# GLA scores as 64 by 64 blocks, with the joining block written into its place

### What does this kernel compute?

```python
def step(s, blk):
    qb, kb, vb, gb = blk
    b = jnp.cumsum(gb, axis=2)
    b_last = b[:, :, -1:, :]
    q_dec = qb * jnp.exp(b)
    att = jnp.where(tri, jnp.einsum('bhtd,bhsd->bhts', q_dec, kb * jnp.exp(-b)), 0.0)
    o = jnp.einsum('bhts,bhsv->bhtv', att, vb) + jnp.einsum('bhtd,bhdv->bhtv', q_dec, s)
    s_new = (jnp.exp(b_last[:, :, 0, :])[..., None] * s
             + jnp.einsum('bhsd,bhsv->bhdv', kb * jnp.exp(b_last - b), vb))
    return s_new, o
```

### Which lines change?

The scores are made as six 64 by 64 blocks, each written straight into its place in the two 128 by 128 score tiles: two diagonal blocks for each direction, then the joining blocks. The mask gets ones where the joining blocks are, once, ahead of the first tile, and the two copies of the joining block and a drain go.

```diff
         def scores_pe(pe, h, p):
-            b, s = psum[4], slice(p * P, (p + 1) * P)
             if p == 0:
                 pe.wait_ge(G["zl"], 2 * h + 2)
                 wait(pe, G["o_ln"], h)
             wait(pe, G["att_d"], 4 * h + p)
+
+            def block(d, rows, cols, keys):
+
+                out = psum[4][rows * GC:(rows + 1) * GC, d * P + cols * GC:d * P + (cols + 1) * GC]
+                at = p * P + cols * GC
+                return pe.matmul(out, keys, qd[h % 2][:, d, at:at + GC], start=True, stop=True)
+
             for d in range(2):
-                pe.matmul(b[:, d * P:(d + 1) * P], ki[h % 2][:, d, s], qd[h % 2][:, d, s], start=True, stop=True)
+                for a in range(2):
+                    block(d, a, a, ki[h % 2][:, d, p * P + a * GC:p * P + (a + 1) * GC])
             for d in range(2):
-                at = p * P + (1 - d) * GC
-                mm = pe.matmul(b[d * GC:(d + 1) * GC, 2 * P + d * GC:2 * P + (d + 1) * GC], kdf[h % 2][:, d, p, :],
-                               qd[h % 2][:, d, at:at + GC], start=True, stop=True)
+                mm = block(d, d, 1 - d, kdf[h % 2][:, d, p, :])
             mm.then_inc(G["att_p"], 1)
 
         def att_dve(dve, h, p):
@@
             for d in range(2):
                 dve.copy_predicated(am[:, d, :], mask[d], b[:, d * P:(d + 1) * P])
-            dve.drain()
-            for d in range(2):
-                dve.tensor_copy(am[d * GC:(d + 1) * GC, d, (1 - d) * GC:(2 - d) * GC],
-                                b[d * GC:(d + 1) * GC, 2 * P + d * GC:2 * P + (d + 1) * GC])
             dve.drain()
             dve.tensor_tensor(atts[:, p, :], am[:, 0, :], am[:, 1, :], ALU.add).then_inc(G["att_d"], 1)
@@ gla_start_dve
             lo_part(dve, GLA0 + 5, 0)
+            for d in range(2):
+
+                dve.memset(masks[d * GC:(d + 1) * GC, d * P + (1 - d) * GC:d * P + (2 - d) * GC], 1.0)
+            dve.drain()
```

### Where does the old version spend its time?

One profiled execution on the slowest core, in us unless ns is written; L12 is line 12 of the kernel. 1 busy time (PEld: TensorE's weight loads), 2 busy tenths in 40 slices (PEclk: granted clock), 3 DMA queues, 4 the chain that ended last, 5 costly groups with the idle time before them and its releaser, 6 DMA issues.

```text
span 1780.6 us, 25055 instructions
## 1 busy us (share of the span) xinstructions
PE 1757.6 (99%) x8558; PEld 1453.6 (82%) x8558; DVE 1092.9 (61%) x1529; ACT 801.5 (45%) x1157; POOL 240.0 (13%) x312
## 2 busy tenths in 40 slices
PE   7999999999999999999999999999999999999998
PEld 5887888887888888888888888888998888888887
DVE  5687777775346666579855666686656653223343
ACT  4666666665322222365323534664434475125521
POOL 0111111110001110022111126121110200000011
PEclk8999999999999999999999999999999999999999
DMA  9334333332545553336665573111121333332232
GB/s 328 107 119 119 119 119 107 107 118 84 166 142 189 188 188 118 107 97 210 192 192 171 190 224 100 48 48 48 47 73 60 95 95 95 102 99 89 95 101 70
DMA packets 72129, 220.86 MB, mean 124 GB/s; under 512 B 9328, under 2 KB 19952, under 8 KB 72048
## 3 DMA queue, kind: packets, MB, share of 16 engines
q1 hardware_dynamic: 52704, 160.20, 28.5%
q0 software_dynamic: 17632, 56.83, 10.3%
q10 hardware_dynamic: 1712, 2.75, 0.4%
HBM read 217.52 MB, written 2.23 MB: 123 GB/s over the span
## 4 chain that ended last, share of the span: by engine, by line
PE 92%; DVE 3%; ACT 1%; DVEq 1%; issue 0%; ACTq 0%
PE bank L406 23%; PE bank L408 23%; PE bank L407 23%; PE bank L1210 3%; PE bank L1212 3%; PE bank L1211 3%; PE bank L437 1%; PE bank L438 1%; PE bank L439 1%; PE bank L1262 1%; PE bank L1261 1%; PE bank L1263 1%; PE bank L630 1%; PE bank L1493 1%; PE bank L634 1%; PE bank L1489 1%
## 5 line engine op out<-in xcount | busy, mean ns | idle before, releaser
L372 ACT ACTIVATE whi<-wraw 128x1024 fp32r<-128x1024 f32 x278 | 293.8, 1058 | 445.1 <-PE bank L408 341.1
L392 DVE TENSOR_TENSOR wlo<-wraw,whi 128x1024 fp32r<-128x1024 f32 x278 | 342.6, 1234 | 192.2 <-ACT whi L372 173.8
L406 PE MATMUL bank<-uhi,whi 128*128 128x512 f32 x1140 | 447.1, 392 | 0.0
L408 PE MATMUL bank<-uhi,wlo 128*128 128x512 f32 x1140 | 443.8, 389 | 0.0
L407 PE MATMUL bank<-ulo,whi 128*128 128x512 f32 x1140 | 443.6, 389 | 0.0
L406 PE MATMUL bank<-vhi,whi 128*128 128x512 f32 x648 | 253.1, 391 | 0.0
L408 PE MATMUL bank<-vhi,wlo 128*128 128x512 f32 x648 | 252.1, 389 | 0.0
L407 PE MATMUL bank<-vlo,whi 128*128 128x512 f32 x648 | 252.1, 389 | 0.0
L408 PEld LDWEIGHTS bank<-uhi,wlo 128*128 128x128 f32 x1140 | 214.0, 188 | 44.9
L407 PEld LDWEIGHTS bank<-ulo,whi 128*128 128x128 f32 x1140 | 214.1, 188 | 43.6
L406 PEld LDWEIGHTS bank<-uhi,whi 128*128 128x128 f32 x1140 | 214.1, 188 | 43.6
(11 more groups left out here) (413 smaller groups left out, 2419.8 us busy)
## 6 DMA issues: line engine op xcount, KB each, us to landing
wraw<-in_units SPq DMA_DIRECT2D x280, 512.0 KB, 3.5
aring<-in_ada POOLq DMA_DIRECT2D x160, 256.0 KB, 3.8
slab<-in_ada SPq DMA_DIRECT2D x32, 256.0 KB, 7.7
es<-decay_rows POOLq DMA_DIRECT2D x32, 256.0 KB, 3.9
eac<-decay_rows POOLq DMA_DIRECT2D x32, 128.0 KB, 2.8
x<-in_xT SPq DMA_DIRECT2D x4, 512.0 KB, 5.6
xr<-in_xT ACTq DMA_DIRECT2D x1, 2048.0 KB, 12.4
outT<-xr SPq DMA_DIRECT2D x12, 128.0 KB, 1.8
```

The costliest lines, as they stand in the source:

```text
L372: act.activation(whi[:, at % SLOTS, :], wraw[:, at % RAW, :], ACT.Copy).then_inc(w_hi, 1)
L392: dve.tensor_tensor(wlo[:, at % SLOTS, :], wraw[:, at % RAW, :], whi[:, at % SLOTS, :].bitcast(f32), ALU.subtract).then_inc(w_split, 1)
L406: pe.matmul(out, wh, rhs_hi(k), start=first and k == 0, stop=False)
L408: mm = pe.matmul(out, wl, rhs_hi(k), start=False, stop=last and k == KT - 1)
```

### How fast was the old version?

| | us |
|---|---|
| median of 3 runs | 1785.27 |
| lowest and highest | 1781.18, 1785.42 |
| the profiled execution, its own time | 1782.25 |
| its span in the trace | 1780.6 |
| PE busy | 1757.6 (99%) |
| PEld busy | 1453.6 (82%) |
| DVE busy | 1092.9 (61%) |
| ACT busy | 801.5 (45%) |

### What did the forecast say?

The prediction took TensorE to set the time in the GLA phase. From 1785.3 us it took 0.3 us for sixteen shorter score tiles and 0.4 us for waits on VectorE, giving 1784.6 us, range 1780.0 to 1789.5 us.

### Did it help?

About level: a run takes 0.31% less time than it did.

The changed kernel took 1777.03 us (median of 7 runs, 1775.05 to 1778.73) and the kernel before 1785.04 us (median of 7 runs, 1779.12 to 1785.42). The ratio is 0.9969 with a 95% interval of 0.9959 to 0.998, so the gain is 5.5 us, with 3.6 to 7.3 us as its bounds. The two spans in the traces are 1774.4 and 1780.6 us, 6.2 us apart.

The account below looks back on a forecast made before the run.

Parts of the forecast that it names:

- That TensorE bounds the kernel, and that the old tile cost 0.80 us: GLA phase: TensorE sets the time, waiting 0.4 us for VectorE; four wide matmul records 0.54 us plus four narrow 0.26 us.
- That a narrow record keeps the 0.065 us it had, so that twelve cost 0.78 us: Score tiles on TensorE: twelve narrow records cost 0.78 us, 0.02 us less a tile, 0.3 us less in sixteen.
- That the pace would hold where one narrow record follows another on the same half of the rows: Score tiles on TensorE: narrow records keep 0.065 us each, also where neighbours write the same half of the rows.
- That VectorE's relief is worth at most 0.4 us: VectorE loses 7.1 us of copies and sixteen drains, off the path; gives back at most TensorE's 0.4 us of waits.
- the scores' result 0.5 us earlier, which nobody waits for: Score tiles: the change puts the scores' result 0.5 us earlier, but nobody waits for it.
- The way to the slow side, in which a narrow block is bound by its own load of 0.134 us: Score tiles: load or half switch binds; tile 1.61 us, kernel 1798 us; chance 0.09 for slower by over 0.3%.
- The starting time of the sum, 1785.3 us: Whole kernel before the change: the 1785.3 us from which the forecast subtracted 0.3 and 0.4 us.

### Why was the prediction wrong?

The prediction was 1784.6 us, with a range from 1780.0 to 1789.5 us and 0.85 for a time within 0.3%. Measured were 1777.03 us against 1785.04 us, a ratio of 0.9969 (0.9959 to 0.998). The time lies below the range.

**The main cause.** The kernel is faster because TensorE, which sets the time, makes a score tile in 0.60 us in place of 0.80 us. Fifteen of the sixteen tiles gain this, 3.2 us together; behind the first, TensorE waits for ScalarE and gains nothing. The part of the trace with the score tiles went from 167.42 to 163.08 us, 4.3 us less. With the blocks made 64 by 64 on TensorE and VectorE's copies left in, a tile took 0.59 us and this part of the trace 2.64 us less. The rest, 1.1 us, are waits of TensorE for VectorE, nearly all in the first head: with the copies and the drain taken from VectorE alone, a tile cost 0.81 us as ever and this part was 1.08 us shorter.

**That TensorE bounds the kernel, and that the old tile cost 0.80 us:** right. TensorE was 99% busy before and after, and with only VectorE's copies taken out the tile still took 0.81 us.

**That a narrow record keeps the 0.065 us it had, so that twelve cost 0.78 us:** this is the step that failed. It expected 0.3 us from sixteen tiles; fifteen of them gave 3.2 us and the first none. The 0.065 us came from dividing the 0.26 us between the first of four narrow records and the next instruction by four. That distance holds something paid once a tile: after the change eight narrow records start within 0.28 us, 0.035 us each, and the last four have 0.22 us to the next instruction, 0.055 us each. Inside the group two records on different halves start together every 0.058 us, which is 0.029 us for one more record. The 0.54 us of the four wide records held a cost paid once too. Wide records start 0.11 us apart, but the switch to narrow ones came 0.21 us after the last of them, since the first narrow load starts only with its own matmul. After the change this switch lies at the tile's start, where the first narrow matmul comes 0.10 us late. The new tile is thus one switch of 0.10 us and 0.50 us for twelve records and the way out of the group, not 0.78 us.

**That the pace would hold where one narrow record follows another on the same half of the rows:** this nearly holds, at 0.057 us a record, but the change has hardly such a place. Its order changes the half at every block, where the prediction expected the same pace, and there it fails. With the same six blocks sorted by half, they took 0.67 us in place of 0.50 us, and the part of the trace with the score tiles grew by 2.58 us, of which 2.45 us lie in fifteen tiles, 0.16 us each. Two neighbours that write different halves overlap. The Trainium skill says so in TensorEngine Tiling (Array Packing), Key Properties: different tiles of the array can load and multiply in parallel. The traces agree, with 0.07 against 0.11 us a matmul. The same section of the Trainium skill says that a change of the tiling mode drains the engine. The 0.10 us at the switch fits this, though no record shows a drain as such. Of the 0.21 us that a tile gained, the alternation accounts for 0.16 us; the remaining 0.05 us were not taken apart further.

**That VectorE's relief is worth at most 0.4 us:** too small. The bound was the sum of two waits of the matmuls, 0.2 us each, and only one of them was on a state. But it is the weight loads that are held up first: before, two loads of the state waited 0.54 and 0.44 us for VectorE's update, and where a load cannot run ahead the matmul behind it comes late even if no wait is listed for the matmul. VectorE was behind mainly in the first head, and there the copies and drains of four tiles stood ahead of the decayed queries and the state updates. With them gone 1.08 us came back. The prediction also had the scores' result 0.5 us earlier, which nobody waits for: the half microsecond came, but what stood behind it on VectorE started earlier too, and TensorE had waited for that. The two parts also depend on each other: the faster tiles with VectorE's copies left in met a new wait of 0.34 us for the decayed queries, so the parts alone sum to 3.72 us and together give 4.34 us.

**The way to the slow side, in which a narrow block is bound by its own load of 0.134 us:** did not come about. The narrow loads last as long as before, 0.136 us, but they overlap one another, eight within 0.31 us.

**The starting time of the sum, 1785.3 us:** high against later runs. It was the median of three runs; seven had 1785.04 us, but 29 later runs of the same kernel had 1782.61 us. This matters, for with 4.3 us in place of 0.7 us the sum would still have given 1781.0 us, inside the range. From 1782.6 us it gives 1778.3 us, below the range; the 1.3 us from there to 1777.03 us stay open.

**What the time holds beside this.** The medians are 8.0 us apart and the ratio says 5.5 us; the traces show 4.34 us from the change. The time of a run goes with the clock that it was granted, and among runs of a mean granted clock of 0.995 the changed kernel is 4.6 us ahead (1777.9 against 1782.6 us). In the two profiled runs the remaining 1.8 us lie ahead of the changed work, and 1.5 us of that are a stretch near 55 us in which about half of the clock was granted in the run of before (0.53 and 0.61 in two slices of 2 us) and all of it after. The 4.34 us lie within the interval of 3.6 to 7.3 us.

### What carries over to other kernels?

Where an output needs only blocks of 64 by 64, TensorE gains by making just those, in an order in which neighbours write different halves of the partitions. With the blocks sorted by half, a tile gained 0.05 us here in place of 0.21 us. The switch from 128-wide to 64-wide weights was paid once for all the narrow blocks of a tile, which speaks for keeping them together; no run here split them. A mean over a few records holds the entry and the exit of the group: take the distance of neighbours inside the group for what one more costs, and the ends apart. To see what TensorE waits for, read the waits of its weight loads too, and look for the stage where the other engine is behind, not at its share of the span. Before a forecast of a few microseconds, see how far the runs of the same kernel lie apart and which clock each was granted.

### What did the runs show of the hardware beyond expectation?

A 64-column fp32 matmul with 64-wide weights costs 0.07 us when the half of the rows alternates and 0.11 us when it does not; the 128-column one with 128-wide weights takes four records 0.11 us apart for two matmuls, 0.22 us each. Two narrow matmuls on different halves, 0.14 us, thus cost less than one wide one. On one half alone two narrow ones cost as much as one wide one.

The granted clock fell to about half (0.53 from 54 to 56 us in the kernel before) in two of the five traces, at nearly the same place, and cost 1.5 us. The view has TensorE busy throughout, but busy is not dense: right ahead of the fall stood 24 records of one-column matmuls, which start at 50.93 and 53.42 us:

```profile
50.93 1.84 PE L2481 MATMUL bank<-c_act,slab 128*128 128x1 f32 x16
...
53.42 1.04 PE L2488 MATMUL bank<-con,macc 128*128 128x1 f32 x8
54.32 0.78 PE L1210 MATMUL bank<-uhi,whi 128*128 128x512 f32 x1
```

The other traces have the same matmuls, three of them without a fall, so why it fell in two is open.
